# Expert down weights read as four whole rows per partition, with the hidden values regrouped to match

## The diff under test

The down weights of an expert are loaded with four consecutive rows per partition: partition p holds rows 4p to 4p+3, 16 KB in one run, where it held rows p, 128+p, 256+p and 384+p, in runs of 4 KB. The hidden values must have the same rows on the same partitions. VectorE therefore writes its product grouped by the residue of the hidden column modulo 4 (it reads with a stride of four elements and writes 64 in a row), and TensorE turns it with eight products of 64 columns each, against a 64-column part of the identity, where two full turns of 128 x 128 were. The down product takes the turned values by residue. The amounts of data and the sizes of the other products are as before.

```diff
-        moe = carve([("xg", KC, PICKS + SLOTS), ("xw", 2, KC, SLOTS), ("silu", T), ("hid", T),
+        moe = carve([("xg", KC, PICKS + SLOTS), ("xw", 2, KC, SLOTS), ("silu", T), ("hid", FC, SLOTS),
...
-        moe["hidT"] = work[:, D + 2 * T:D + 3 * T].rearrange("q (a b) -> q a b", a=2)
+        moe["hidT"] = work[:, D + 2 * T:D + 3 * T].rearrange("q (a b) -> q a b", a=FC)
...
             def down_src(l, e):
-                return p["moe_w_down"][l, bass.ds(e, 1)].rearrange("o (c p) f -> p (o c) f", p=P)
+                return p["moe_w_down"][l, bass.ds(e, 1)].rearrange("o (p c) f -> p (o c f)", c=FC)
...
                 def turn_hidden(e):
                     pe.wait_ge(m["hid"], e + 1)
-                    for j in range(2):
-                        mm = pe.transpose(psum[:, 6, j * P:(j + 1) * P], moe["hid"][:, j * P:(j + 1) * P], ident)
+                    for f in range(FC):
+                        for hf in range(2):
+                            at = slice(hf * SLOTS, (hf + 1) * SLOTS)
+                            mm = pe.matmul(psum[at, 6, f * SLOTS:(f + 1) * SLOTS], moe["hid"][:, f, :], ident[:, at],
+                                           start=True, stop=True)
                     mm.then_inc(m["hid_turned"], 1)
...
                             mm = pe.matmul(psum[hf * SLOTS:(hf + 1) * SLOTS, 5, :],
-                                           moe["hidT"][:, f % 2, (f // 2) * SLOTS:(f // 2 + 1) * SLOTS],
+                                           moe["hidT"][:, f, :],
                                            w[:, f, hf * 512:(hf + 1) * 512], start=(f == 0), stop=(f == FC - 1))
...
                 def hidden(e, bank):
                     dve.wait_ge(m["silu"], e + 1)
-                    V.tensor_tensor(moe["hid"], moe["silu"], psum[:, bank, 256:512], ALU.mult).then_inc(m["hid"], 1)
+                    V.tensor_tensor(moe["hid"].rearrange("q c k -> q k c"),
+                                    moe["silu"].rearrange("q (k c) -> q k c", c=FC),
+                                    psum[:, bank, 256:512].rearrange("q (k c) -> q k c", c=FC), ALU.mult).then_inc(m["hid"], 1)
```

More of the change, by code:

```diff
@@ L173, in build @@
         moe["selw"] = work[:, D + T:D + 2 * T].rearrange("q (a b c) -> q a b c", a=NT, b=2)
-        moe["hidT"] = work[:, D + 2 * T:D + 3 * T].rearrange("q (a b) -> q a b", a=2)
+        moe["hidT"] = work[:, D + 2 * T:D + 3 * T].rearrange("q (a b) -> q a b", a=FC)
         zero = moe["xw"].rearrange("q a b c -> q (a b c)")[:, 0:BANK]
-        logits_T = moe["hid"][0:CHOICES, :]
+        logits_T = moe["hid"].rearrange("q c k -> q (c k)")[0:CHOICES, :]
         ovf = carve([("wg", KC, P), ("wu", KC, P), ("wd", D), ("silu", T), ("hid", T)])
```

## The program it belongs to

```python
def hier_moe(h, w_rg, b_rg, w_re, b_re, w_gate, w_up, w_down):
    ...                       # group top-1, then expert top-2: combine[token, expert]
    y = jnp.zeros_like(t)
    for e in range(N_EXPERTS):                                   # 32
        hid = jax.nn.silu(t @ w_gate[e]) * (t @ w_up[e])         # [256, 1024] @ [1024, 512]
        y = y + combine[:, e:e + 1] * (hid @ w_down[e])          # [256, 512] @ [512, 1024]
    return y.reshape(B, S, D)
```

## Baseline

| | |
|---|---|
| median of 3 runs | 1263.47 us (1260.74 to 1266.34) |
| the profiled execution | 1262.53 us, span 1260.9 us |
| PE (products) busy | 1169.0 us, 93% |
| PEld (weight loads of TensorE) busy | 626.5 us |
| VectorE, ScalarE busy | 288.0 us, 268.3 us |
| DMA | 436.36 MB in 78869 packets, 346 GB/s over the span |
| chain that ended last, by engine | PE 53%, DMA 41% |

### Its profile

How to read it: one execution, slowest core, us unless ns; L and a number is a source line. 1 busy time by engine, 2 the same in 40 slices (tenths; PEclk the granted TensorE clock), 3 DMA queues, 4 the chain that set the end, 5 groups by cost and what they waited for, 6 DMA issues and landing times.

```text
span 1260.9 us, 17396 instructions
## 1 busy us (share of the span) xinstructions
PE 1169.0 (93%) x7014; PEld 626.5 (50%) x7014; DVE 288.0 (23%) x784; ACT 268.3 (21%) x625; POOL 48.0 (4%) x51
## 2 busy tenths in 40 slices
PE   6998889999999989999989999999999998998997
PEld 3445465455454444444448855555445544444443
DVE  3365351110010010010128944301110110001001
ACT  2166321111111111111134552111111111111111
POOL 0000002000000000000003800000000000000000
PEclk9999999999999999999999999999999999999999
DMA  9793116999999999999999133399999999999995
GB/s 329 264 352 121 67 67 217 416 419 421 423 424 423 423 422 421 420 421 422 424 394 380 80 134 134 134 408 421 423 420 421 421 424 423 422 422 423 422 419 224
DMA packets 78869, 436.36 MB, mean 346 GB/s; under 512 B 16240, under 2 KB 16592, under 8 KB 62448
## 3 DMA queue, kind: packets, MB, share of 16 engines
q1 hardware_dynamic: 78160, 435.15, 84.9%
q0 software_dynamic: 672, 0.71, 0.2%
HBM read 434.79 MB, written 1.05 MB: 346 GB/s over the span
## 4 chain that ended last, share of the span: by engine, by line
PE 53%; DMA 41%; DVE 2%; ACT 2%; issue 1%; SPq 1%; DVEq 0%; ACTq 0%
DMA ring<-in_moe_w_up 37%; PE psum L664 18%; PE psum L692 7%; PE psum L459 6%; PE psum L703 5%; PE psum L538 5%; DMA ring<-in_moe_w_down 2%; PE psum L651 2%; PE psum L479 2%; PE psum L584 2%; DMA ring<-in_diff_w_in 1%; PE psum L672 1%; PE psum L386 1%; PE psum L613 1%; PE psum L523 1%
## 5 line engine op out<-in xcount | busy, mean ns | idle before, releaser
L664 PE MATMUL psum<-ring,scratch 128*64 128x256 f32 x4096 | 479.9, 383 | 39.4 <-DMA ring<-in_moe_w_gate 19.8
L664 PEld LDWEIGHTS psum<-ring,scratch 128*64 128x64 f32 x4096 | 283.8, 137 | 230.6 <-issue 76.6
L692 PE MATMUL psum<-ring,h 128*64 128x512 f32 x1024 | 231.5, 594 | 14.8 <-DMA ring<-in_moe_w_down 14.3
L1413 DVE TENSOR_TENSOR scratch<-scratch,psum 128x256 f32<-128x256 f32 x64 | 27.0, 421 | 557.5 <-ACT scratch L999 557.5
L1010 ACT ACTIVATE h<-psum 64x512 f32<-64x512 f32 x128 | 75.7, 592 | 332.5 <-PE psum L692 330.9
L692 PEld LDWEIGHTS psum<-ring,h 128*64 128x64 f32 x1024 | 73.0, 137 | 137.8 <-issue 129.8
L703 PE MATMUL psum<-h 128*128 128x512 f32 x256 | 118.3, 605 | 2.8 <-ACT h L1010 2.8
L459 PE MATMUL psum<-ring,hT 128*128 128x512 f32 x192 | 85.0, 594 | 1.9 <-DMA ring<-in_diff_w_in 1.9
L1003 ACT ACTIVATE h<-psum 128x256 f32<-128x256 f32 x64 | 24.6, 384 | 248.3 <-PE psum L672 248.3
L703 PEld LDWEIGHTS psum<-h 128*128 128x128 f32 x256 | 46.0, 189 | 61.9 <-issue 61.9
L999 ACT ACTIVATE scratch<-psum 128x256 f32<-128x256 f32 x64 | 24.6, 384 | 180.1 <-PE psum L664 180.1
(11 more groups left out here) (196 smaller groups left out, 629.6 us busy)
## 6 DMA issues: line engine op xcount, KB each, us to landing
ring<-in_moe_w_gate SPq DMA_DIRECT2D x64, 2048.0 KB, 29.9
ring<-in_moe_w_up SPq DMA_DIRECT2D x64, 2048.0 KB, 35.4
ring<-in_moe_w_down SPq DMA_DIRECT2D x64, 2048.0 KB, 33.6
ring<-in_diff_w_in SPq DMA_DIRECT2D x6, 2048.0 KB, 19.6
ring<-in_conv_w_in SPq DMA_DIRECT2D x4, 2048.0 KB, 24.3
ring<-in_diff_w_out SPq DMA_DIRECT2D x2, 2048.0 KB, 17.7
ring<-in_conv_w_out SPq DMA_DIRECT2D x2, 2048.0 KB, 20.2
x<-in_x SPq DMA_DIRECT2D x2, 512.0 KB, 4.1
```

What stands on the lines that cost most here:

```text
L664: mm = pe.matmul(psum[hf * SLOTS:(hf + 1) * SLOTS, bank, col:col + 256], rows_in[:, c, :], w[:, c, hf * 256:(hf + 1) * 256], start=(c == 0 ...
L692: mm = pe.matmul(psum[hf * SLOTS:(hf + 1) * SLOTS, 5, :], moe["hidT"][:, f % 2, (f // 2) * SLOTS:(f // 2 + 1) * SLOTS], w[:, f, hf * 512:( ...
```

## A guess before measuring

TensorE was taken to bound each expert stage early and the weight stream later; faster down weights save 26 to 30 us, the small products' cost stays hidden: 1263.5 less 28, 1236 us, range 1226 to 1253.

## Timing with the edit

Change in run time: -0.87%.

| | before | after |
|---|---|---|
| median | 1262.58 us, 6 runs (1260.74 to 1266.34) | 1251.11 us, 6 runs (1250.41 to 1256.65) |
| span of the profiled execution | 1260.9 us | 1249.7 us |
| DMA packets for the same 436 MB | 78869 | 54296 |
| rate in the streams of expert weights | 422 GB/s | 428 GB/s |

The ratio of the times is 0.9913, with a 95% interval of 0.9893 to 0.9933: 11.5 us less, a gain of 0.9%. The forecast was 1236 us (range 1226 to 1253), a gain of 28 us. The direction was right, and less than half of the gain came.

What follows compares the result with a forecast made beforehand.

Steps and rivals of the forecast that it cites:

- What bounds the kernel: Expert stages: TensorE leads early, 13.01 us per expert; weight loads lead from 348.86 and 993.83 us, 14.9 us per expert.
- Which pieces are slow: Expert weight stream: the slow third of each 15 us period is the down weights, in four rows of 4 KB.
- By how much they are slow: Down pieces in the stream: 399 GB/s against 434, 5.26 us against 4.83, a gain of 0.43, perhaps 0.5 us each.
- How the saving adds up: Both expert streams: about 30 down pieces per stage, 60 x 0.43 to 0.5 us, 26 to 30 us.
- The cost of the small products: The turn on TensorE: eight small products need 0.5 to 1.0 us against 0.44, adding 0.1 to 0.5 us per expert.
- slack: TensorE in the expert stages: about 38 us in the first, about 33 in the second; some 18 left after the gain.
- VectorE's write: Before the turn: the strided write comes some 4 us before the turn needs it, so it is hidden.

## Looking back

### Why the prediction was right in its direction and wrong in its size

**The main cause.** The gain is the faster stream of expert weights. The stream sets the end of both expert stages before and after the change, and it went from 422 to 428 GB/s, from 14.91 to 14.68 us per expert (6.29 MB). With the new load alone the kernel took 1253.0 us; with the whole change 1251.1; with the rest of the change and the old load 1264.3, beside 1262.3 of the kernel before.

**What bounds the kernel: right.** The forecast said that TensorE leads early in each stage and the weights at its end, and that the weights decide the time. After the change the weights lead from 400 and from 1001 us on, where they led from 349 and 994. With 1.7 us of TensorE's work taken out of every second expert the kernel took 1250.2 us, and its experts still came every 14.68 us.

**Which pieces are slow: right.** The slow third of every 15 us was put down to the down weights in their 4 KB runs, and it vanished with them.

**By how much they are slow: the step that failed.** The forecast added its 28 us up as 60 down pieces times 0.43 to 0.5 us, and the second factor was about twice too large. It came from 434 and 399 GB/s for the two kinds of run, read from the DMA view in slices of 2.5 us, six to a period of 15 us, by averaging four fast and two slow slices. The forecast even held that the slices blur the pieces and that the true gain may be larger than the one it read. It was smaller: 0.23 us per down piece. With all expert weights in 4 KB runs the stream moved 410 GB/s, 5.12 us per piece of 2 MB, and with all in 16 KB runs 428, 4.90 us. The DMA view of before held these numbers. Of the six slices, the first behind the slow third is too high (451, 447, 457, 455, 452, 459) and the first of the slow third too low (390, 380, 378, 380, 392, 387); both are at edges of a piece, and their errors, about 25 each way, cancel only in the sum of all six. The three inner fast slices average 429 GB/s and the second slow one 410. The forecast put the high edge slice with the fast ones and the low one with the slow ones, and so it widened a gap of 19 GB/s to 35. The edges come from the view: it counts a packet whole in the slice in which it starts, and in the trace of before a packet of 16 KB takes 615 ns and one of 4 KB 164. With the bytes of each packet spread over its duration, the same 100 us give 427 to 429 in the inner fast slices, 410 or 411 in the second slow one, and 415 to 421 in the two at the edges.

**How the saving adds up.** Some 28.7 experts per stage pass in the stream. In the first stage of before it runs from the refilling at about 212 us to the last down product at 642 us, and 430 / 14.91 is 28.8. So 57 x 0.23 is about 13 us, where the forecast had 28. The medians differ by 11.5 us and the spans of the two profiled executions by 11.2. In those two, the stretch from the gate product behind TensorE's wait for VectorE's copy to the last down product became 6.1 us shorter in the first stage and 4.1 us in the second, 10.2 together. Of the missing 3 us, 1.65 went to a fall of TensorE's clock at the start of the second stream, described below. Some 0.6 us stayed in the last microseconds, where TensorE finishes at its own pace: the last down product starts 11.4 us earlier, while the last weights land about 12 us earlier. The kernel with the new load alone had no such fall, and its two stretches were 12.3 us shorter. The remaining 1 us of the spans' difference lies outside the streams, within the scatter of single executions.

**The cost of the small products: wrong, without effect.** The forecast expected 0.1 to 0.5 us more per expert on TensorE, hidden by slack. The turn costs nothing even where TensorE leads: 25.92 us for two experts, against 26.02, also with the old load. The two full turns (of 128 x 128 values) of before had left TensorE's weight loading idle for 0.39 us ahead of them, and the eight half-width products run on without that pause; their 0.71 us of weight loads fill what the pause and the turns took.

**VectorE's write: hidden, but by less than the forecast held.** The forecast had the write ready some 4 us before the turn. That holds for every second expert, where TensorE has a combining product to do in between. For the others, where TensorE leads, the write of before ended 0.77 us ahead of the turn. The one of after is 0.18 us longer and ended 0.27 us ahead (start, us, engine, line, kernel after):

```profile
348.33 0.61 DVE L1416 TENSOR_TENSOR scratch<-scratch,psum 128x256 f32<-128x256 f32 x1 [13.32 <-ACT scratch L1002]
...
349.21 0.71 PEld L674 LDWEIGHTS psum<-con,scratch 128*64 128x64 f32 x16
```

TensorE waited for it once per stage, 0.7 us, at the last expert, where it had waited 0.6 us before.

**The cost of a packet.** From the packet counts, a DMA engine takes 160 ns for a packet of 4 KB and 612 ns for one of 16 KB. If a packet is a fixed part and a part by bytes, the fixed part is (4 x 160 - 612) / 3, about 9 ns, an estimate from two sizes. "DMA: Bandwidth & Descriptors" in the Trainium skill, section "Why small descriptors are slow (HBM only)", states a fixed overhead of about 3 cycles per packet on a bus inside the DMA engine. At the 850 MHz of the fabric that is 3.5 ns, an estimate from the figures of that page. The runs agree that the cost per packet is small, and show more of it. Section "Where 436 GB/s comes from" has a ceiling of 435 GB/s for 16 ports; the mean rate of every stream here stays under it, the one of 16 KB runs at 428.

### What to carry to other kernels

When a stream of weights sets the end, price a change of run length by the time per packet and not by the look of short slices: here 16 KB runs moved 428 GB/s and 4 KB runs 410, so a piece of 2 MB gains 0.22 us, and with a third of the traffic changed the stream gains 1.5%. If slices of a periodic pattern are used, leave out those at the edges between two kinds of transfer, as a packet is counted whole where it starts. Read the time per expert from where products start on landed weights and not from where transfers are issued. Ask also who holds the end once the bound loosens: here TensorE needs 13.0 us per expert and the weights 14.7, so there is room for about 1.7 us more per expert.

### What the runs showed of the hardware that was not expected

**Eight half-width products in the time of two full turns.** Between the two halves of the gate product, two turns of 128 x 128 values or eight products with results of 64 x 64 fit alike: the halves start 2.24 us apart either way.

**A strided VectorE write of the same size takes 599 ns instead of 421.** The section on the change says that it reads with a stride and writes in a row. The code and the trace show the opposite: the record of the instruction has 256 elements in one run for both sources and 4 by 64 for the destination. It reads its float32 values in a row and writes consecutive ones 64 elements apart. "SBUF — State Buffer" in the Trainium skill, section "Door 1: The DMA port swizzle (why `[64,N]` ≈ `[32,N]`)", says that SBUF has lines of 16 bytes and that "each access that crosses to a new line pays a penalty". The trace agrees in direction, with 178 ns more for 256 writes that each change the line. No run here has a strided read or another step.

**Issuing transfers in 4 KB runs held SyncE up.** The issue of one up piece before, and then after (start, us, engine, line):

```profile
334.22 8.17 SPq L269 DMA_DIRECT2D ring<-in_moe_w_up  x1
```

```profile
333.32 0.33 SPq L269 DMA_DIRECT2D ring<-in_moe_w_up  x1
```

Between 215 and 600 us an issue took 3.3 us in the mean and 13.7 at most before, and 0.33 us after. It was 3.2 us with the new turn and the old load, and 0.33 with the new load alone, so it goes with the load. The DMA engines were busy all the while in both kernels (a share of 1.01 from 300 to 600 us), so the stream lost nothing by it.

**A short fall of TensorE's clock at the start of the second stage.** Windows of the kernel after (us, busy PE, PEld, DVE, ACT, POOL, granted clock, DMA share, GB/s):

```profile
803.00:807.00 4.00, 2.34 (x8) 1.06 (x6) 0.88 (x2) 0.95 (x2) 0.00 (x0) 1.00 0.91 389
807.00:809.00 2.00, 1.69 (x9) 1.00 (x11) 0.59 (x2) 0.00 (x0) 0.00 (x0) 0.61 0.00 0
809.00:811.00 2.00, 2.00 (x19) 1.30 (x17) 0.00 (x0) 0.00 (x0) 0.00 (x0) 0.54 0.00 0
811.00:813.00 2.00, 2.00 (x32) 1.45 (x30) 0.00 (x0) 0.38 (x1) 0.00 (x0) 1.00 0.00 0
```

```profile
807.31 3.61 PE L664 MATMUL psum<-ring,scratch 128*64 128x256 f32 x16 [1.97 <-DVE scratch L1412]
```

For some 3.5 us the clock was at its lower level of 1.2 GHz, and it fell as TensorE began again after a wait of 1.97 us. The same 16 products took 1.95 us at full clock behind a wait of 1.97 or 1.98 us in the profiled executions of all five other kernels here. So the same wait was followed by the fall in one execution and not in others, and since the weight buffers are refilled only when TensorE has used them, the 1.65 us were passed on to the start of the stream.
